# Last feed-forward group reordered by token chunk, with its down products and norm between its units

**Profiler page.** One profiled execution on the slowest core, in us unless ns is written; L12 is line 12 of the kernel. 1 busy time (PEld: TensorE's weight loads), 2 busy tenths in 40 slices (PEclk: granted clock), 3 DMA queues, 4 the chain that ended last, 5 costly groups with the idle time before them and its releaser, 6 DMA issues. The chain is left out here.

```text
span 1761.0 us, 23407 instructions
## 1 busy us (share of the span) xinstructions
PE 1600.0 (91%) x9406; PEld 1377.4 (78%) x9406; DVE 614.6 (35%) x971; ACT 407.4 (23%) x701; POOL 395.9 (22%) x429
## 2 busy tenths in 40 slices
PE   6999999988868879849959999999999999999993
PEld 5788888878545557638849999999999999999982
DVE  2233111016546544533541223323333333323236
ACT  4300122112034444532332211111111111111111
POOL 4254300013322220003561211111111111111117
PEclk9999999988779999969979999999999999999997
DMA  5323334137161119942425545535455354443425
GB/s 184 105 92 120 125 119 153 45 150 226 45 198 49 49 48 410 416 163 77 133 84 174 150 118 152 154 100 161 112 149 149 100 161 122 139 150 112 142 60 179
DMA packets 120272, 245.29 MB, mean 139 GB/s; under 512 B 20652, under 2 KB 82364, under 8 KB 115045
## 3 DMA queue, kind: packets, MB, share of 16 engines
q1 hardware_dynamic: 111400, 157.15, 27.9%
q0 software_dynamic: 6976, 71.32, 13.3%
q10 hardware_dynamic: 1824, 15.83, 2.2%
HBM read 214.08 MB, written 106.21 MB: 182 GB/s over the span
## 5 line engine op out<-in xcount | busy, mean ns | idle before, releaser
L1824 POOL TENSOR_TENSOR f_lo<-f_t,f_hi 128x362 fp32r<-128x362 f32 (+1 forms) x66 | 60.7, 919 | 644.2 <-ACT f_hi L1875 644.2
L471 PE MATMUL z_ps<-w_hi,h_hi 128*128 128x512 f32 x496 | 195.0, 393 | 5.4 <-POOL h_lo L327 5.4
L471 PE MATMUL z_ps<-w_lo,h_hi 128*128 128x512 f32 x496 | 194.3, 392 | 0.0
L471 PE MATMUL z_ps<-w_hi,h_lo 128*128 128x512 f32 x496 | 194.3, 392 | 0.0
L1988 PE MATMUL gate_ps<-h_hi,gu_hi 128*128 128x362 f32 (+1 forms) x528 | 173.6, 329 | 11.7 <-DVE gu_lo L1917 11.7
L1936 DVE TENSOR_TENSOR acc<-acc,d_ps 128x512 f32<-128x512 f32 (+1 forms) x198 | 135.6, 688 | 116.6 <-PE d_ps L1999 116.6
L1988 PE MATMUL gate_ps<-h_hi,gu_lo 128*128 128x362 f32 (+1 forms) x528 | 173.7, 329 | 0.0
L1988 PE MATMUL gate_ps<-h_lo,gu_hi 128*128 128x362 f32 (+1 forms) x528 | 173.2, 328 | 0.0
L1928 DVE TENSOR_TENSOR f_t<-s_t,up_ps 128x362 f32<-128x362 f32 (+1 forms) x66 | 35.1, 532 | 394.7 <-ACT s_t L1873 394.7
L1988 PE MATMUL up_ps<-h_hi,gu_lo 128*128 128x362 f32 (+1 forms) x528 | 172.9, 327 | 0.0
L1988 PE MATMUL up_ps<-h_lo,gu_hi 128*128 128x362 f32 (+1 forms) x528 | 171.9, 326 | 0.0
(11 more groups left out here) (208 smaller groups left out, 2641.5 us busy)
## 6 DMA issues: line engine op xcount, KB each, us to landing
ks_sample<-cache_k_win POOLq DMA_DIRECT2D x60, 544.0 KB, 6.1
vs_sample<-cache_v_win POOLq DMA_DIRECT2D x60, 544.0 KB, 7.4
raw<-w_gu SPq DMA_DIRECT2D x88, 256.0 KB, 6.2
K<-cache_k_win SPq DMA_DIRECT2D x8, 2048.0 KB
w_raw<-w_in SPq DMA_DIRECT2D x14, 1024.0 KB
z_scratch<-z_out SPq DMA_DIRECT2D x56, 256.0 KB, 2.0
raw<-w_down SPq DMA_DIRECT2D x22, 512.0 KB, 4.8
zr<-z_scratch SPq DMA_DIRECT2D x8, 1024.0 KB, 10.3
```

The source lines that it names most:

```text
L471: mm = pe.matmul(z_ps[t % 3][:, :], x[:, k, end - 128:end], w[:, par, k, :], start=(k, n) == first, stop=(k, n) == last)
L1824: pool.tensor_tensor(f_lo[cut], f_t[:, 0:n], f_hi[cut].bitcast(F32), ALU.subtract).then_inc(f_lo_ready, 1)
```

**Timings so far.**

| | us |
|---|---|
| median of 3 runs (1754.23 to 1760.03) | 1754.79 |
| the profiled execution's own time | 1762.5 |
| its span | 1761.0 |
| TensorE busy | 1600.0 (91%) |
| VectorE busy | 614.6 (35%) |
| ScalarE busy | 407.4 (23%) |
| GpSimd busy | 395.9 (22%) |
| gate products, 362 columns (some 364), first of three forms, each | 0.329 busy, 528 of them |

**Reference program.**

```python
def rmsnorm(x, g):
    xf = x.astype(jnp.float32)
    y = xf * lax.rsqrt(jnp.mean(xf * xf, axis=-1, keepdims=True) + NORM_EPS) * g.astype(jnp.float32)
    return y.astype(x.dtype)
...
    h = rmsnorm(x, g_pre_ffn)
    gu = h @ w_gu                                   # D_MODEL 1024 -> 2 * D_FF, D_FF = 2816
    gate, up = gu[..., :D_FF], gu[..., D_FF:]
    f = (jax.nn.silu(gate) * up) @ w_down
    x = x + rmsnorm(f, g_post_ffn)
```

**Modification.** The token chunks become 384, 384 and 320 instead of 364, 362 and 362, so that each ends on a tile. The last group takes its six units chunk by chunk (both slices of a chunk, then the next chunk) instead of slice by slice. The down products of the group before run after its units 1 and 2, nine half tiles each. Its own down products, with square, mean, root, scale, residual and store, run for three tiles after each of the units 3, 4 and 5; the separate last step is gone. The second slice's gate and up weights are needed at unit 1 instead of unit 3. In GpSimd's order the low part of unit 4 and of unit 5 stands behind the roots and residuals of three tiles. The root is taken over all 128 partitions of a tile.

```diff
     GROUPS = D_FF // (128 * SUB)
-    CHUNKS = ((0, 364), (364, 362), (726, 362))
+    CHUNKS = ((0, 384), (384, 384), (768, 320))
     UNITS = SUB * len(CHUNKS)
     DOWN_AFTER = (0, 3, 4, 4, 4, 3)
+    LAST = GROUPS - 1
+    place = lambda g, u: (u % SUB, u // SUB) if known(g, LAST) else (u // len(CHUNKS), u % len(CHUNKS))
     SHARE = (L - DEC_T) // ((GROUPS - 1) * UNITS)
...
         stat, mhalf = sb("stat6", [128, 3, TT]), sb("mhalf6", [128, 1])
-        s_t, f_t = sb("s_t", [128, 364]), sb("f_t", [128, 364])
+        s_t, f_t = sb("s_t", [128, 384]), sb("f_t", [128, 384])
         f_hi, f_lo = (sb(n, [128, 2, SUB, NTOK], F32R) for n in ("f_hi", "f_lo"))
...
                 step(2 * i + 2, 0)
-            step(GROUPS - 2, 1)
-            step(GROUPS - 1, 0)
-            step(GROUPS, 1)
+            step(LAST - 1, 1)
...
                 def step(g, par):
-                    if known(g, GROUPS):
-                        load_down(GROUPS - 1, 2, GROUPS - 1)
-                        return
                     if not known(g, 0):
...
                     load_gu(g, 1, 2 * g + 1)
-                    if not known(g, GROUPS - 1):
+                    if not known(g, LAST):
                         load_gu(g, 2, 2 * g + 2)
...
                 over_steps(sp, step)
-                sp.wait_ge(lo_ready, piece(GROUPS - 1, 2, 2))
+                step(LAST, 0)
+                load_down(LAST, 2, LAST)
+                sp.wait_ge(lo_ready, piece(LAST, 2, 2))
                 load_x(1)
...
             def _(pool):
+                def low(g, par, u):
+                    if not known(g, 0):
+                        copy_windows(pool, A, kept, ((g - 1) * UNITS + u) * SHARE, SHARE)
+                    sub, chunk = place(g, u)
+                    c, n = CHUNKS[chunk]
+                    cut = (slice(None), par, sub, slice(c, c + n))
+                    pool.wait_ge(f_hi_ready, UNITS * g + u + 1)
+                    pool.tensor_tensor(f_lo[cut], f_t[:, 0:n], f_hi[cut].bitcast(F32), ALU.subtract).then_inc(f_lo_ready, 1)
+
                 def step(g, par):
-                    if known(g, GROUPS):
-                        return
                     for u in range(UNITS):
-                        if not known(g, 0):
-                            copy_windows(pool, A, kept, ((g - 1) * UNITS + u) * SHARE, SHARE)
-                        c, n = CHUNKS[u % 3]
-                        cut = (slice(None), par, u // 3, slice(c, c + n))
-                        pool.wait_ge(f_hi_ready, UNITS * g + u + 1)
-                        pool.tensor_tensor(f_lo[cut], f_t[:, 0:n], f_hi[cut].bitcast(F32), ALU.subtract).then_inc(f_lo_ready, 1)
+                        low(g, par, u)
...
                 pool.memset(mhalf[:, :], -0.5).then_inc(half_set, 1)
+                pool.memset(stat[:, :, :], 1.0).then_inc(half_set, 1)
                 for n, (p_out, s_out) in enumerate((("k_prompt", "ks_sample"), ("v_prompt", "vs_sample"))):
...
                 over_steps(pool, step)
-                pool.wait_ge(half_set, 1)
+                pool.wait_ge(half_set, 2)
...
                     pool.wait_ge(mean_ready, t + 1)
-                    if t == PT:
-                        pool.wait_ge(y_ready, t - 1)
-                    pool.tensor_tensor(stat[rows(t), 2, t:t + 1], stat[rows(t), 1, t:t + 1], mhalf[rows(t), :],
-                                       ALU.pow).then_inc(rstd_ready, 1)
-
-                root(0)
-                for t in range(TT):
-                    if t + 1 < TT:
-                        root(t + 1)
-                    pool.wait_ge(rstd_ready, min(t + 2, TT))
+                    pool.tensor_tensor(stat[:, 2, t:t + 1], stat[:, 1, t:t + 1], mhalf[:, :], ALU.pow).then_inc(rstd_ready, 1)
+
+                def finish(t):
                     if t == PT:
...
                                        ALU.add).then_inc(y_ready, 1)
+
+                for u in range(UNITS):
+                    low(LAST, 0, u)
+                    if u < 3:
+                        continue
+                    for t in range(3 * u - 9, 3 * u - 6):
+                        root(t)
+                        if t % 3:
+                            finish(t - 1)
+                    finish(t)
                 pool.wait_ge(kept, 16 * (4 + 2 * (GROUPS - 1) * UNITS))
...
                 def unit(g, par, u):
-                    c, n = CHUNKS[u % 3]
+                    sub, chunk = place(g, u)
+                    c, n = CHUNKS[chunk]
                     act.wait_ge(unit_done, UNITS * g + u + 1)
...
                     act.wait_ge(f_ready, UNITS * g + u + 1)
-                    act.copy(f_hi[:, par, u // 3, c:c + n], f_t[:, 0:n]).then_inc(f_hi_ready, 1)
+                    act.copy(f_hi[:, par, sub, c:c + n], f_t[:, 0:n]).then_inc(f_hi_ready, 1)
                 def step(g, par):
-                    if known(g, GROUPS):
-                        act.wait_ge(down_done, GROUP_D * g)
-                        split((0, 1), raw_wd, wd, 80 * g)
-                        for t in range(TT):
-                            act.wait_ge(added, whole(t))
-                            if t:
-                                act.wait_ge(squared, t)
-                            else:
-                                act.wait_ge(lo_ready, piece(GROUPS - 1, 2, 2))
-                            act.activation(squares[rows(t), :], acc[rows(t), t, :], ACT.Square,
-                                           accum_out=stat[rows(t), 0, t:t + 1]).then_inc(squared, 1)
-                        return
                     if not known(g, 0):
...
                     for u in (3, 4):
-                        if not known(g, GROUPS - 1):
-                            act.wait_ge(unit_done, UNITS * g + 3)
-                            split((u - 3,), raw_gu, gu(0), 80 * g + 96)
+                        act.wait_ge(unit_done, UNITS * g + 3)
+                        split((u - 3,), raw_gu, gu(0), 80 * g + 96)
                         unit(g, par, u)
...
+                def square(t):
+                    act.wait_ge(added, whole(t))
+                    if t:
+                        act.wait_ge(squared, t)
+                    else:
+                        act.wait_ge(lo_ready, piece(LAST, 2, 2))
+                    act.activation(squares[rows(t), :], acc[rows(t), t, :], ACT.Square,
+                                   accum_out=stat[rows(t), 0, t:t + 1]).then_inc(squared, 1)
+
+                act.wait_ge(half_set, 2)
                 split((0, 1), raw_gu, gu(0), 32)
                 over_steps(act, step)
+                act.wait_ge(down_done, GROUP_D * LAST)
+                split((0, 1), raw_wd, wd, 80 * LAST + 32)
+                act.wait_ge(unit_done, UNITS * LAST)
+                split((0, 1), raw_gu, gu(1), 80 * LAST + 64)
+                for u in range(UNITS):
+                    unit(LAST, 0, u)
+                    if u == 2:
+                        act.wait_ge(down_done, GROUP_D * GROUPS)
+                        split((0, 1), raw_wd, wd, 80 * LAST + 80)
+                    if u >= 3:
+                        for t in range(3 * u - 9, 3 * u - 6):
+                            square(t)
...
                 def unit(g, u):
-                    c, n = CHUNKS[u % 3]
+                    n = CHUNKS[place(g, u)[1]][1]
                     dve.wait_ge(silu_ready, UNITS * g + u + 1)
...
                 def step(g, par):
-                    if known(g, GROUPS):
-                        split(piece(GROUPS - 1, 2, 0), (0, 1), raw_wd, wd(wd_hi), wd(wd_lo))
-                        dve.wait_ge(g_landed, 16)
-                        for t in range(TT + 2):
-                            if t < TT:
-                                add(g, par, 2 * t, 2)
-                            if 1 <= t <= TT:
-                                mean(t - 1)
-                            if t >= 2:
-                                scale(t - 2)
-                        return
                     if not known(g, 0):
...
                     for u in range(1, UNITS):
-                        if u in (3, 4) and not known(g, GROUPS - 1):
+                        if u in (3, 4):
                             split(piece(g, 2, 0), (u - 3,), raw_gu, gu(gu_hi, 0), gu(gu_lo, 0))
...
                 over_steps(dve, step)
+                split(piece(LAST, 0, 0), (0, 1), raw_wd, wd(wd_hi), wd(wd_lo))
+                split(piece(LAST, 1, 0), (0, 1), raw_gu, gu(gu_hi, 1), gu(gu_lo, 1))
+                dve.wait_ge(g_landed, 16)
+                for u in range(UNITS):
+                    unit(LAST, u)
+                    if u in (1, 2):
+                        add(LAST, 0, 9 * u - 9, 9)
+                    if u == 2:
+                        split(piece(LAST, 2, 0), (0, 1), raw_wd, wd(wd_hi), wd(wd_lo))
+                    if u >= 3:
+                        for t in range(3 * u - 9, 3 * u - 6):
+                            add(GROUPS, 1, 2 * t, 2)
+                            if t % 3:
```

(27 more changed lines are left out.)

**Effect.** The kernel now needs 0.77% more time.

| | kernel before | changed kernel |
|---|---|---|
| median, us | 1754.79 | 1769.59 |
| lowest to highest, us | 1754.23 to 1760.03 (5 runs) | 1768.39 to 1771.46 (5 runs) |
| ratio, 95% interval | | 1.0077 (1.0061 to 1.0094) |
| the profiled execution's own time / span | 1762.5 / 1761.0 | 1771.46 / 1769.9 |

The change costs about 14.8 us.

A forecast was written before the change was run, and what follows sets the result against it. TensorE was taken to bound the feed-forward stage, with VectorE and GpSimd normalizing the last tiles behind it. TensorE ending about 11 us later, less 6.5 us of backlog, gave about +4 us: 1758.5 us, range 1748 to 1770.

The forecast's parts named there:

- the ten ordinary groups to cost the same: Ten groups before the last: unchanged number of products and 384 + 384 + 320 columns, so no added time.
- The strongest way to a slower end: Products of 320 columns, paced by weight load, cost like 362: 0.019 us on 96 products in 11 groups, 20 us; slower 0.38.
- The wait for the second weight slice: Last group's second unit: slice finished at 1640.9, first result picked up at 1635.3; TensorE waits 5.4 us, plus 2.4 slow clock.
- The wait for the last low part: Before the last three tiles: TensorE waits about 6.9 us for GpSimd's low part, plus 2.4 us of slow clock.
- The 20 us that the forecast gave this queue: GpSimd's roots and residuals of three tiles, at 1.5 and 2.3 us each, run some 20 us past the unit before.
- The gain at the end: Behind TensorE's end: with only three tiles queued, the last residual comes about 12 us after it instead of 18.5.
- The sum of the last group: TensorE ends about 11 us later (-6 + 7.8 + 9.3), the backlog behind it gives back 6.5: about +4 us.
- the slow clock behind the old wait for down weights: Behind the removed 3.53 us wait: 26 products at 0.23 us saved, 6 us in all with the wait.

**Why the prediction was right in the last group and wrong on the ten groups before it.**

The forecast was 1758.5 us, some 4 us more than before, with a range of 1748 to 1770. It was 1769.59, inside that range by 0.4 us. That it lies inside is luck: the sum had no term for 8 to 9 us of the loss, 6.6 in the ten groups and about 2 ahead of the stage. The loss of 0.77% is clear of the noise (interval 0.61 to 0.94); "slower" had been given a chance of 0.38 and "same" 0.4, and the forecast doesn't say how large a loss counts as slower.

**The main cause: the chunk sizes, in ten groups that the change otherwise leaves alone.** The step that failed was that 384 + 384 + 320 columns "are as many as before, so I expect the ten ordinary groups to cost the same". With the new sizes alone in the old order the ten groups took 709.3 us in the trace instead of 701.8, and the kernel 1762.4 us instead of 1756.8; with the new order and the old sizes in these groups they took 700.7 us and the kernel 1761.1 instead of 1769.6. So the sizes are 5.7 to 8.5 us of the 14.8 (12.8 against the 27 runs of the kernel before). TensorE works without a gap there, and a tenth of a microsecond in one chunk's block of 24 products is paid four times a group (gate and up, in two slices).

The strongest way to a slower end that was named, 1779 us, had the place right and the mechanism wrong. It held that 320 columns might cost as much as 362, being paced by the weight load. They don't: 24 products take 3.52 us, 0.458 ns a column, the same price as 384 columns (0.460). What was lost is that the old second chunk, 362 columns from column 364, was cheaper than its count, 3.85 us for 24 where 0.46 ns a column gives 4.00. The row for it could be read before: the page's mean for gate products joins two sizes, and only the blocks by chunk show 4.02, 3.85 and 3.95 us. Why that chunk is cheap is not settled: with 362 columns from 0 and 364 from 362, both blocks cost 4.00.

The Trainium skill, "TensorE: Matmul & The Clock Gate", section "Back-to-back issue gap", gives an isolated product's distance as its columns over 2.4 GHz plus 2.5 ns, and says that in a stream of many columns this counts too much. By that formula the two splits of 1088 columns cost the same. This case doesn't agree: the split alone moved the kernel by 5.7 us, and in this stream 384 columns take 176.5 ns (4.235 us over 24), more than the estimate of 162.5 that the formula gives.

**A cost that the forecast left out: the stage starts about 2 us later.** The change lets ScalarE wait, before the first weights are split, for a fill that GpSimd does only after zeroing the accumulator (7.78 us). TensorE's idle time ahead of the first gate product was 13.67 us in all five kernels with the new order and 11.38 to 12.04 in the three with the old one. With these 1.6 to 2.3 us the traced loss is 12.2 to 12.9 us instead of 10.6, where the timed runs have 12.8 against the larger sample of the kernel before. This price is read from the traces; no run tests it alone.

**The wait for the second weight slice was as forecast.** Forecast were 5.4 us and 2.4 of slow clock, read from when the slice had been finished before (the two times that were named for it are 5.6 apart). Measured were 4.96 and 2.78. With the slice loaded and split ahead of the down weights the wait was gone and the kernel took 1763.3 us, 6.3 less (7.6 in the trace).

**The wait for the last low part was as forecast.** Forecast were 6.9 us and 2.4; measured 7.09 and 1.73. GpSimd made it behind the roots and residuals of three tiles, VectorE's product for it stood behind three scales. The 20 us that the forecast gave this queue are not the sum of the prices that it named, as three roots and three residuals make 11.4; measured are 21.6, from the end of the unit before (1714.6) to the start of the low part. GpSimd still had the residuals of two earlier tiles, that unit's own low part and four copies of the windows to do, and waited for down products and scales. So the queue was right in its place and length, and its working was incomplete. With these scales and residuals moved behind it the wait fell to 2.96 us and the kernel took 1766.3, 3.3 less (4.5 in the trace). Part of the length of this queue is that the two engines slow each other. VectorE's timeline in the changed kernel has a scale beside a root of GpSimd, and one beside a residual:

```profile
1723.72 1.28 DVE L1960 SCALAR_TENSOR_TENSOR acc<-acc,stat,g_post 128x1024 f32<-128x1024 f32 x1
...
1729.29 3.38 DVE L1960 SCALAR_TENSOR_TENSOR acc<-acc,stat,g_post 128x1024 f32<-128x1024 f32 x1 [0.44 <-POOL stat L1840]
```

The scale takes 1.28 us beside the root and 3.38 beside the residual. In turn the root takes 1.52 us beside that scale, and 0.56 where no instruction of VectorE runs. The Trainium skill, "GPSIMD Engine Reference", section "1. Specifications", says that GpSimd shares its SBUF interfaces with VectorE, with contention for instructions that read two inputs from SBUF, as a scale does; the trace agrees.

**The gain at the end was as forecast.** From the last product to the last residual, 18.5 us were to become 12, and became 12.2. To the end of the span it is 22.6 us instead of 29.0.

**The sum of the last group was right.** +11 on TensorE and -6.5 behind it were forecast; the traces have +10.3 and -6.4, and the order alone cost 4.3 us in the timed runs. But one subtracted term is not certain: the slow clock behind the old wait for down weights, 2.4 us, was in the trace of the kernel before and missing behind the same 3.53 us wait in the run that changed only the sizes. In the run that moved one boundary by two columns it was 1.5 us. Where it is missing, the order costs that much more.

**With the three costs behind the first gate product undone, the new order wins.** With the old sizes in ten groups, the second slice first and the last low part first, the kernel took 1748.8 us against 1757.7 in the same comparison, 0.36% faster (0.19 to 0.53), as the sum had it, and that with the later start still in it. The idea of finishing tiles between the units is sound; it lost by its boundaries, by two orders of work around it and by a wait put ahead of the stage.

**What to carry to other kernels.**

Where TensorE works without a gap, price a new split of the columns from the blocks of each chunk in the trace and not from the count of columns: here two splits with the same sum differed by 0.7 us in every group. When work is moved ahead, look at both ends of it: what it needs earlier (the second weight slice) and what now queues behind it on a shared engine (the last low part behind three tiles' residuals). Both could be read from rows of the kernel before, to within half a microsecond for each wait. And put a new wait only ahead of the instruction that needs it: ScalarE needs the fill for its squares in the last group, and the wait for it ahead of ScalarE's first instruction cost about 2 us.

**What was not expected of the hardware.**

The distance between products depends on which columns are read, not only on how many: 24 products of 362 columns took 3.85 us from column 364, 3.95 from column 726 and 4.00 from column 0, each at a granted clock of 1.00. And waits of the same length were followed by different clocks. With one of 3.53 us the ten microseconds around it had a granted clock of 0.66 in one execution and of 1.00 in another; behind one of 2.96 us the next products stood 0.43 us apart in one execution and 0.23 in another.
